# The first layer's down projection: front chunks of all slots first, then eight of its 22 depth tiles as seven block products

## The edit

The down projection of the first layer is taken apart. First the front chunk (depth tiles 0 to 6) of all four slots is multiplied plainly, each into two banks, and VectorE adds each to x. Then, for each slot in turn, depth tiles 7 to 14 are computed as seven block products of 128x128 weight blocks by 256 columns, and depth tiles 15 to 21 plainly; VectorE adds both to x, separately. For the block products VectorE makes four turned operands of g (sums of blocks, in PSUM) with ScalarE's rounding between, once, during the front chunks; it makes sums of weight blocks for every slot. Their storage is that of `xg_hi` and `xg_lo`, so the next layer's operands are made after the last block products. The second layer's down projection stays as it was. In the diff some semaphores and later repeated helpers are left out.

```diff
+DOWN_A, DOWN_B, DOWN_C = (0, 7), (7, 8), (15, 7)
 OCH = [(0, 4), (4, 4), (8, 4), (12, 4), (16, 3), (19, 3)]
...
+
+    g_t_hi = [sb(f"g_t_hi{i}", 48 + 4 * i, [P, 4, SEQ], F32R) for i in range(4)]
...
+    def slot_a(j):
+        return S_D + j
+
+    def slot_b(j):
+        return S_D + PAIRS + 2 * j
+
+    def slot_c(j):
+        return S_D + PAIRS + 2 * j + 1
...
+    G_STEPS = {0: 3, 1: 5, 3: 7, 2: 10}
+    G_ORDER = (0, 1, 3, 2)
+    g_acc = banks[:, 6:8, :].rearrange("p b (k c) -> p (b k) c", k=2)
+
+    def g_block(g, j, n):
+
+        k = DOWN_B[0] + 4 * j
+        return g[:, k:k + 4, SEQ * n:SEQ * (n + 1)]
+
+    def down_operand(q):
+
+        if q in (0, 3, 5):
+            return g_block(g_hi, int(q > 0), int(q == 5)), g_block(g_lo, int(q > 0), int(q == 5))
+        i = {1: 0, 2: 1, 4: 2, 6: 3}[q]
+        return g_t_hi[i], g_t_lo[i]
...
@@ -567,13 +617,13 @@
                 sp.dma_start(x_res[:, :, :], x_spill2.ap()).then_inc(reloaded2, 16)
 
             if l < DEPTH - 1:
-                for j in range(0, PAIRS // 2):
-                    for n in range(2):
-                        for c, kt in enumerate(DCH):
-                            s = S_D + 6 * j + 3 * n + c
-                            load(s, block_of(w_down, (2 * j + n) * CW, kt), n=kt[1])
-                            if s == S_D + 3:
-                                reload()
+                for j in range(PAIRS):
+                    load(slot_a(j), block_of(w_down, j * CW, DOWN_A), n=DOWN_A[1])
+                    if j == 2:
+                        reload()
+                for j in range(PAIRS):
+                    load(slot_b(j), block_of(w_down, j * CW, DOWN_B))
+                    load(slot_c(j), block_of(w_down, j * CW, DOWN_C), n=DOWN_C[1])
             else:
                 for g in range(2):
                     for c, (k0, n) in enumerate(OCH):
...
+            def down_low(j):
+                pool.wait_ge(down_hi, 5 * j + 1)
+                nc.gpsimd.tensor_tensor(a1_lo[0][:, :, :], raw[0][:, :, 0:P], f32(a1_hi[0][:, :, :]), ALU.subtract)\
+                  .then_inc(down_lo, 1)
+                for i in range(3):
+                    pool.wait_ge(down_hi, 5 * j + 3 + i)
+                    if i == 0:
+                        pool.wait_ge(lo_vector, low_n(l, slot_b(j)))
+                    nc.gpsimd.tensor_tensor(ds_lo[i][:, :, :], ds[i][:, :, :], f32(ds_hi[i][:, :, :]), ALU.subtract)\
+                      .then_inc(down_lo, 1)
+                pool.wait_ge(hi_split, 2 * l * PLAIN + 2 * (nth(slot_b(j)) + 1))
+                nc.gpsimd.tensor_tensor(a22_lo[0][:, :, :], raw[0][:, 4:8, P:2 * P], f32(a22_hi[0][:, :, :]), ALU.subtract)\
+                  .then_inc(lo_pool, 1)
+
+            for j in range(2, PAIRS):
+                split(slot_a(j), n=DOWN_A[1])
             for j in range(PAIRS):
-                for c in range(len(DCH)):
-                    if j + c:
-                        split(S_D + 3 * j + c + 1, n=DCH[(c + 1) % 3][1])
-                    if c == 0:
-                        for _ in range((0, 1, 2, 2)[j]):
-                            next(sums)
-            for _m in sums:
+                down_low(j)
+                split(slot_c(j), n=DOWN_C[1])
+            split(SLOTS)
...
+            def g_turned_hi(i):
+                sc.wait_ge(g_t_made, G_STEPS[i])
+                nc.scalar.activation(g_t_hi[i][:, :, :], g_acc, ACT.Copy).then_inc(g_t_hi_ok, 1)
+
+            def stage_down(j):
+                sc.wait_ge(raw_in[0], l * SLOTS * 8 + 16 * (slot_b(j) // 2 + 1))
+                if j == 0:
+                    sc.wait_ge(conv2_ok, conv_n(l, SZ - 1, 1))
+                else:
+                    sc.wait_ge(down_s1_low, j)
+                nc.scalar.activation(down_stage, raw[0][:, 0:4, P:2 * P], ACT.Copy).then_inc(down_staged, 1)
+
+            def down_round(j):
+                sc.wait_ge(proj_done, proj_n(l, slot_b(j) - 2, 1))
+                nc.scalar.activation(a1_hi[0][:, :, :], raw[0][:, :, 0:P], ACT.Copy).then_inc(down_hi, 1)
+                sc.wait_ge(down_add, 3 * j + 3)
+                nc.scalar.activation(s1_hi[0][:, :, :], down_stage, ACT.Copy).then_inc(down_hi, 1)
+                for i in range(3):
+                    if i == 2:
+                        sc.wait_ge(lo_vector, low_n(l, slot_b(j)))
+                    nc.scalar.activation(ds_hi[i][:, :, :], ds[i][:, :, :], ACT.Copy).then_inc(down_hi, 1)
+                nc.scalar.activation(a22_hi[0][:, :, :], raw[0][:, 4:8, P:2 * P], ACT.Copy).then_inc(hi_split, 2)
+
+            def down_copy(j, n):
+                sc.wait_ge(down_part, 5 * j + n + 1)
+                if n == 1 and j:
+                    sc.wait_ge(down_sum, 2 * j)
+                out = (down_region("c12"), junk[:, :], down_region("c21"))[n]
+                nc.scalar.activation(out, down_region(("c11", "m5", "c12")[n]), ACT.Copy).then_inc(down_seed, 1)
+
+            split(slot_a(2), n=DOWN_A[1])
+            g_turned_hi(0)
+            g_turned_hi(1)
+            split(slot_a(3), n=DOWN_A[1])
+            g_turned_hi(3)
+            g_turned_hi(2)
+            stage_down(0)
+            down_round(0)
             for j in range(PAIRS):
-                for c in range(len(DCH)):
-                    s = S_D + 3 * j + c
-                    if j + c:
-                        split(s + 1, n=DCH[(c + 1) % 3][1])
+                down_copy(j, 0)
+                split(slot_c(j), n=DOWN_C[1])
+                for n in (1, 2):
+                    down_copy(j, n)
+                if j + 1 < PAIRS:
+                    stage_down(j + 1)
+                    down_round(j + 1)
+            split(SLOTS)
+            for j in range(PAIRS):
                 for half in range(2):
                     m = 2 * j + half
                     norm_operands(2 * l + 2, m, evac_n(l, down_evac(j, half)), par[:, C_NEXT + m:C_NEXT + m + 1])
...
@@ -1685,7 +1792,7 @@
                 convolve(SZ - 1, half, half_out(SZ - 1, half))
             for half in range(2):
                 multiply(SZ - 1, half)
-            for t in range(5, FSLOT):
+            for t in range(5, FSLOT if l == DEPTH - 1 else 8):
                 gated_lo(t)
             if l == DEPTH - 1:
                 def out_sum(g, t):
@@ -1723,19 +1830,112 @@
                             nc.vector.tensor_tensor(y_tok[:, t, 0:2 * CW], y_tok[:, t, 0:2 * CW],
                                                     gain_fin[:, 0:2 * CW], ALU.mult).then_inc(y_gain_ok, 1)
                 break
-            for j in range(PAIRS):
-                for c in range(len(DCH)):
-                    s = S_D + 3 * j + c
-                    if j + c:
-                        split(s + 1)
+
+            def g_turn_sum(i):
+
+                terms = {0: ((g_hi, 0, 1), (g_hi, 0, 0), (g_lo, 0, 1), (g_lo, 0, 0)),
+                         1: ((g_hi, 1, 1), None, (g_lo, 1, 1)),
+                         3: ((g_hi, 1, 0), None, (g_lo, 1, 0)),
+                         2: ((g_hi, 1, 1), (g_hi, 0, 1), (g_lo, 1, 1), (g_lo, 0, 1))}[i]
+                blocks = [None if t is None else f32(g_block(*t)) for t in terms]
+                at = G_STEPS[i] - len(blocks) + 1
+                if i == 0:
+                    ve.wait_ge(g_lo_ok, 16)
+                else:
+                    ve.wait_ge(g_t_lo_ok, G_ORDER.index(i))
+                nc.vector.tensor_tensor(g_acc, blocks[0], g_acc if blocks[1] is None else blocks[1], ALU.subtract)\
+                  .then_inc(g_t_made, 1)
+                ve.wait_ge(g_t_made, at + 1)
+                nc.vector.tensor_tensor(g_acc, g_acc, blocks[2], ALU.add).then_inc(g_t_made, 1)
+                if len(blocks) == 4:
+                    ve.wait_ge(g_t_made, at + 2)
+                    nc.vector.tensor_tensor(g_acc, g_acc, blocks[3], ALU.subtract).then_inc(g_t_made, 1)
+
+            def g_turned_lo(i):
+                ve.wait_ge(g_t_hi_ok, G_ORDER.index(i) + 1)
+                nc.vector.tensor_tensor(g_t_lo[i][:, :, :], g_acc, f32(g_t_hi[i][:, :, :]), ALU.subtract).then_inc(g_t_lo_ok, 1)
+
+            def add_a(j):
                 if j == 0:
                     ve.wait_ge(reloaded2, 16 * l + 16)
                 for half in range(2):
                     m = 2 * j + half
-                    ve.wait_ge(proj_done, proj_n(l, S_D + 3 * j + 2, half))
+                    ve.wait_ge(proj_done, proj_n(l, slot_a(j), half))
                     nc.vector.tensor_tensor(x_res[:, m, :], bank[2 * (j % 2) + half][:, :], x_res[:, m, :], ALU.add)\
-                      .then_inc(evacuated, 1)
-                    split_x(2 * l + 2, m, evac_n(l, down_evac(j, half)), par[:, C_NEXT + m:C_NEXT + m + 1])
+                      .then_inc(down_added, 1)
+
+            def down_adds(j):
+                r = raw[0]
+                a11, a12, a22 = r[:, 0:4, 0:P], r[:, 4:8, 0:P], r[:, 4:8, P:2 * P]
+                s2, s3, s4 = (t[:, :, :] for t in ds)
+                ve.wait_ge(down_staged, j + 1)
```

(180 more changed lines are left out.)

3 lines of the change are left out of this document (1 added, 2 removed).

## The computation

```python
def conv_gated_mlp(h, w_up, conv_w, conv_b, w_down):
    up = h @ w_up                      # h: 256 tokens x 1024, w_up: 1024 x 5632
    ...
    conv = sum(pad[:, j:j + s] * conv_w[j] for j in range(CONV_W)) + conv_b
    a, b = jnp.split(conv, 2, axis=-1)
    return (jax.nn.gelu(a) * b) @ w_down          # w_down: 2816 x 1024

def trunk(x, ...):
    for l in range(DEPTH):             # 2 layers
        ...                            # spatial gating, attention, their merge
        x = x + merged @ w_out[l]
        x = x + conv_gated_mlp(rmsnorm(x, g_ffn[l]), w_up[l], conv_w[l], conv_b[l], w_down[l])
    return rmsnorm(x, g_final)
```

## The kernel as it stood

| | |
|---|---|
| measured, median of 3 | 1677.0 us (1676.86 to 1677.33) |
| the profiled execution, its time | 1677.96 us |
| the profiled execution, its span | 1676.2 us |
| TensorE matmul busy | 1667.0 us, 99% of the span |
| TensorE weight load busy | 1452.9 us, 87% |
| VectorE busy | 1046.7 us, 62% |
| ScalarE busy | 870.1 us, 52% |
| GpSimd busy | 851.2 us, 51% |
| granted TensorE clock | 0.999 of full speed |

### Profiler output for the unedited kernel

One profiled execution on the slowest core, in us unless ns is written; L12 is line 12 of the kernel. 1 busy time (PEld: TensorE's weight loads), 2 busy tenths in 40 slices (PEclk: granted clock), 3 DMA queues, 4 the chain that ended last, 5 costly groups with the idle time before them and its releaser, 6 DMA issues.

```text
span 1676.2 us, 24927 instructions
## 1 busy us (share of the span) xinstructions
PE 1667.0 (99%) x9161; PEld 1452.9 (87%) x9161; DVE 1046.7 (62%) x1720; ACT 870.1 (52%) x1605; POOL 851.2 (51%) x816
## 2 busy tenths in 40 slices
PE   9999999999999999999999999999999999999998
PEld 7888888888888999988888888888888889999886
DVE  5668876543348888871146788755334588888642
ACT  4676754222356766752255667532233667767322
POOL 3434432433357888844344333433333678888432
PEclk9999999999999999999999999999999999999999
DMA  7422223222333333342352222322332423333422
GB/s 253 137 76 76 76 92 110 75 100 101 131 131 112 104 101 101 102 163 94 97 198 79 93 82 76 101 89 87 101 142 83 151 89 113 101 101 102 164 94 82
DMA packets 147323, 182.81 MB, mean 109 GB/s; under 512 B 3040, under 2 KB 130706, under 8 KB 146194
## 3 DMA queue, kind: packets, MB, share of 16 engines
q1 hardware_dynamic: 147090, 181.35, 32.0%
q10 hardware_dynamic: 128, 0.09, 0.0%
HBM read 170.92 MB, written 10.50 MB: 108 GB/s over the span
## 4 chain that ended last, share of the span: by engine, by line
PE 89%; DVE 4%; issue 3%; ACT 2%; POOL 2%; POOLq 0%; ACTq 0%
PE banks L1870 14%; PE banks L1869 14%; PE banks L1871 14%; PE banks L2105 7%; PE banks L2106 7%; PE banks L2110 7%; PE banks L1904 3%; PE banks L1905 3%; PE banks L1906 3%; PE banks L2185 2%; PE banks L2184 2%; PE banks L2186 2%; PE banks L1933 2%; PE banks L1960 2%; POOL w_lo L636 1%
## 5 line engine op out<-in xcount | busy, mean ns | idle before, releaser
L636 POOL TENSOR_TENSOR w_lo<-raw,w_hi 128x256 fp32r<-128x256 f32 x604 | 485.6, 838 | 744.0 <-ACT w_hi L738 744.0
L1869 PE MATMUL banks<-xg_hi,w_hi 128*128 128x512 f32 x768 | 300.7, 391 | 0.3 <-POOL w_lo L636 0.3
L1870 PE MATMUL banks<-xg_lo,w_hi 128*128 128x512 f32 x768 | 299.3, 390 | 0.0
L1871 PE MATMUL banks<-xg_hi,w_lo 128*128 128x512 f32 x768 | 298.9, 389 | 0.0
L1290 DVE TENSOR_TENSOR w_lo<-raw,w_hi 128x768 fp32r<-128x768 f32 (+2 forms) x110 | 90.1, 819 | 174.2 <-ACT w_hi L737 174.0
L1871 PEld LDWEIGHTS banks<-xg_hi,w_lo 128*128 128x128 f32 x768 | 144.2, 188 | 30.3
L1869 PEld LDWEIGHTS banks<-xg_hi,w_hi 128*128 128x128 f32 x768 | 144.3, 188 | 30.1 <-POOL w_lo L636 1.2
L1870 PEld LDWEIGHTS banks<-xg_lo,w_hi 128*128 128x128 f32 x768 | 144.3, 188 | 28.6 <-issue 0.2
L737 ACT ACTIVATE w_hi<-raw 128x768 fp32r<-128x768 f32 (+2 forms) x111 | 79.0, 712 | 171.2 <-PE banks L1871 85.2
L679 POOL TENSOR_TENSOR a_lo<-raw,a_hi 128x1024 fp32r<-128x1024 f32 x72 | 148.2, 2059 | 37.6 <-ACT a_hi L1056 37.6
L738 ACT ACTIVATE w_hi<-raw 128x1280 fp32r<-128x1280 f32 (+3 forms) x111 | 150.5, 1356 | 0.0
(11 more groups left out here) (241 smaller groups left out, 4042.2 us busy)
## 6 DMA issues: line engine op xcount, KB each, us to landing
raw<-in_w_in SPq DMA_DIRECT2D x55, 1024.0 KB, 5.0
raw<-in_w_up SPq DMA_DIRECT2D x44, 1024.0 KB, 5.0
raw<-in_w_br SPq DMA_DIRECT2D x16, 1024.0 KB, 4.8
raw<-in_w_down SPq DMA_DIRECT2D x12, 1024.0 KB, 4.9
x_spill<-x_res SPq DMA_DIRECT2D x4, 2048.0 KB, 7.5
x_res<-x_spill SPq DMA_DIRECT2D x4, 2048.0 KB, 9.2
raw<-in_w_out SPq DMA_DIRECT2D x8, 1024.0 KB, 4.7
raw<-in_w_down SPq DMA_DIRECT2D x8, 896.0 KB, 4.5
```

Of the source, the lines that this page charges most:

```text
L636: last = nc.gpsimd.tensor_tensor(w_lo[p_][:, k, :], raw[p_][:, k, :], f32(w_hi[p_][:, k, :]), ALU.subtract)
L1869: nc.tensor.matmul(out, w_hi[w][:, k, cols], x_hi[:, a, :], start=first and k == 0, stop=False)
L1870: nc.tensor.matmul(out, w_hi[w][:, k, cols], x_lo[:, a, :], start=False, stop=False)
L1871: mm = nc.tensor.matmul(out, w_lo[w][:, k, cols], x_hi[:, a, :], start=False, stop=last and k == kt - 1)
```

## Measured

Slower: a run takes 0.77% more time than it did.

The changed kernel takes 1690.5 us (median of 4 runs, 1689.8 to 1692.1) against 1677.2 us: ratio 1.0077, 95% interval 1.0064 to 1.0090. The change makes it 13 us slower; 1685 us was forecast. The profiled execution took 1691.1 us, its span 1689.3 us against 1676.2 us.

What follows compares the result with a forecast made beforehand. TensorE was taken to bound the stage; VectorE's chain 13 us late less 3.2 saved gave +10 us, or +5 at a quicker pace, with 0 to 2 us for the next layer: forecast 1685 us, range 1678.5 to 1692.

Steps and rivals of the forecast that it cites:

- The block form's gain: Down projection: block products can save TensorE only 4 x 0.8 = 3.2 us, and moved chunks give nothing.
- VectorE's chain behind the front chunks: VectorE's serial work from 731.0 us, 42 us, makes the first block's second product 13 us late, or 8 us.
- quicker pace of VectorE: At three low parts in 3.49 us, VectorE's twenty wide operations take 5 us less: 8 us late, +5 us.
- the third front chunk: First place TensorE would show the delay: its bank is freed by an addition standing behind the first turned operand.
- The duration of a wide operation: VectorE's chain: fourteen operations of 128x1024 taken at 1.42 us each, 19.9 us.
- The start of the next layer: End of the down projection: all eight next-layer operands crowd into the last chunk, 0 to 2 us left for it.

Runs made afterwards that it cites:

- the last low parts of g later: Changed kernel with VectorE's last three low parts of g moved after the first slot's block sums and the front additions: 1688.25 us.
- the high parts ahead of the squares: Changed kernel with ScalarE making the next layer's high parts for x tiles 0 to 5 before the squares: 1691.55 us.
- the early sums: Changed kernel with high parts first, and squares of x tiles 0 to 5 and their running sums made between later slots' block products: 1688.0 us.

## Review

### Why the prediction was right on the direction and short on the size

The main cause of the 13 us: VectorE's making of the four turned operands of g stood, in program order, before the additions and block sums that TensorE needed next. With that work left out (and the block products reading plain blocks of g) the kernel took 1680.2 instead of 1690.5 us. The second cause, 5.75 us in the trace, is the start of the next layer, whose operands and sums were all pushed behind the last block products. With the high parts of these operands made first, and six of the eight squares and their sums earlier, the kernel without turned operands went on from 1680.2 to 1674.2 us. Against both stand about 3 us that the block form gives.

- **The block form's gain, forecast 3.2 us: right.** After the first, a slot's seven block products took 10.07 us in the trace, where eight plain depth tiles took 10.9 us. With both causes removed the down projection took 117.0 us instead of 120.1, and the kernel 1674.2 us instead of 1677.6: the gain is left whole.
- **VectorE's chain behind the front chunks, forecast 8 to 13 us late: right in place and size.** The forecast added up VectorE's work in program order from 731 us on; by that sum the first block's second product would start near 773 us, and at a quicker pace of VectorE 5 us earlier. It started at 770.2 us, 10.1 us after the 760.1 us at which TensorE would have come to it; less the 3.1 us gained that is 7.0 of the 7.5 us by which the down projection grew. The wait also showed first where it was forecast, at the third front chunk (2.3 us), and then before the first block product (5.6 us). With the turned operands left out the down projection took 10.5 us less (127.6 to 117.2 us).
- **The duration of a wide operation, taken as 1.42 us: too long for most.** That was the mean of eleven low parts of g, which took 1.22 to 1.77 us each. The fourteen sums and low parts of the turned operands took 1.22 to 1.23 us each, 17.2 us instead of 19.9. Of the three low parts of g behind them two took 1.21 us and one 3.36 us, with GpSimd at work beside them for 3.04 us. So the chain was 39 us long and not 42.
- **The start of the next layer, for which 0 to 2 us were left: this is the term that was mis-sized. It cost 5.75 us**, 3.2 us of it in waits and some 1.75 us in half clock. The forecast saw that eight operands crowd into the last chunk, but not the order in which they wait for one another. ScalarE makes a high part, then that tile's square, in turn; the third square needs a buffer back, and so waits for GpSimd's first sum of squares, and GpSimd was first at the low part of the next weight slot (4.28 us). The next high part came 2.75 us late. VectorE's three low parts behind it took 4.61 us beside GpSimd's running sums, where such a part alone took 0.75 us; the last two additions into x stand behind these on VectorE, and TensorE waited three times, 3.2 us. Behind that 0.58 of the clock was granted from 857 to 861 us; with the turned operands left out the same waits passed at full clock, and the stretch took 14.9 us instead of 16.65. Making the high parts first took the waits for operands away and put one of 3.0 us for the sum of squares in their place (14.0 us); only with six of the eight squares and their sums made earlier as well was the stretch back at 10.9 us.
- **The clock was not in the sum.** TensorE's idle time cost more than itself: after 5.6 us without work the granted clock was 0.50 (1.2 GHz), and the first block's products stepped 0.21 us apart instead of 0.12 until 771.6 us. Those 18 products took some 1.6 us longer. But twelve of them stood ahead of the second product, which waited for VectorE until 770.1 us in any case; only the other six, some 0.55 us, made the stage longer. At the next layer's start the half clock cost some 1.75 us. The Trainium skill, "TensorE: Matmul & The Clock Gate", section "What's actually happening", knows these two clocks and makes the lower one the state of an idle array; the clock of 0.50 granted after those 5.6 us agrees.

The range of 1678.5 to 1692 us held the time; the 5 us by which it missed the forecast of 1685 are the next layer's start, 3.75 to 5.75 us over the 0 to 2 us left for it. What stays open: with the turned operands left out and the next layer's start as it was, executions spread from 1677.9 to 1684.2 us, and only the quickest was traced. The mean granted clock of these ten goes with their time: 0.999 in the two quickest (1677.9 and 1678.7 us), 0.997 in three of the four slowest (1680.8 to 1684.2 us), 0.998 in the rest. Once the next layer's waits were gone too, ten of eleven executions lay between 1673.7 and 1675.0 us. So half clock has a part in the spread; that it stood behind the next layer's waits is likely, but was not shown.

### What to carry to other kernels

Fewer products pay only if the engines that prepare them have the time before the first of them: count their work in program order against the plain work that is to hide it, here 39 us of VectorE's chain (731 to 770 us) against the 29 us that TensorE had left before it wanted the result. When storage forces a later stage's preparation behind the last product, follow it through every engine, buffers and running sums included: with an order of eight high parts and eight squares, the wait sat on an engine that the forecast did not look at. An order that removes one wait has to be checked against the next consumer: twice here part of the wait came back at a later product.

### What the runs showed of the hardware that was not expected

- The same VectorE operation on 128x1024, both of whose operands lie in SBUF, took 1.21 us alone and once, beside a GpSimd low part of 3.04 us that reads SBUF too, 3.36 us (the first line below has the shortest, the median and the longest of three, in ns). Sums with an operand in PSUM kept their 1.22 and 1.23 us while GpSimd worked from 747.65 to 750.70 us. The changed kernel, 759 to 766 us and 747 to 752 us:

```profile
L1740 DVE TENSOR_TENSOR g_lo<-g_f,g_hi x3: 1211/1215/3361, 760.0 to 764.4; 128x1024 fp32r<-128x1024 f32 x3
760.34 3.04 POOL L759 TENSOR_TENSOR a_lo<-raw,a_hi 128x1024 fp32r<-128x1024 f32 x1 [9.64 <-ACT a_hi L1228]
...
747.65 3.05 POOL L686 TENSOR_TENSOR w_lo<-raw,w_hi 128x256 fp32r<-128x256 f32 x4 [8.59 <-ACT w_hi L801]
749.13 1.22 DVE L1846 TENSOR_TENSOR banks<-g_hi,banks 128x1024 f32<-128x1024 f32 x1
```

  The Trainium skill, "SBUF — State Buffer", section "SBUF: two separate sides", has the two engines share one port pair, held for a whole instruction, which a VectorE operation with two SBUF inputs needs against a GpSimd operation that reads SBUF; these rows agree.
- Which of the two engines gave way differed between executions. The wait before the third front chunk was 2.3 us in the changed kernel's trace and 3.4 us in three others, with edits only behind that place: the last low parts of g later, the high parts ahead of the squares, and the early sums. In these three VectorE's weight split and first sum ahead of that chunk, with both operands in SBUF, took 1.1 us longer beside a GpSimd low part of 4.9 us; in the changed kernel they kept their time, and GpSimd's low part took 5.2 us. The changed kernel, then the one with the last low parts of g later:

```profile
734.29 0.96 DVE L1397 TENSOR_TENSOR w_lo<-raw,w_hi 128x768 fp32r<-128x768 f32 x1
735.16 1.23 DVE L1846 TENSOR_TENSOR banks<-g_hi 128x1024 f32<-128x1024 f32 x1
...
733.75 1.49 DVE L1397 TENSOR_TENSOR w_lo<-raw,w_hi 128x768 fp32r<-128x768 f32 x1
735.17 1.76 DVE L1846 TENSOR_TENSOR banks<-g_hi 128x1024 f32<-128x1024 f32 x1
```

- The same wait left the clock in different states. After the 2.3 us it was 1.00. After the 3.4 us it was 0.59 and 0.50 from 742.4 to 746 us in two of the traces, with products 0.43 us apart instead of 0.23; in the third, with the early sums, it was 1.00 from 746.2 to 750 us.
